# Gathers of the experts' rows that add onto the residual stream as they land, and one gating moved to VectorE

**Profile.** One profiled execution on the slowest core, in us unless ns is written; L12 is line 12 of the kernel. 1 busy time (PEld: TensorE's weight loads), 2 busy tenths in 40 slices (PEclk: granted clock), 3 DMA queues, 4 the chain that ended last, 5 costly groups with the idle time before them and its releaser, 6 DMA issues.

```text
span 752.3 us, 7867 instructions
## 1 busy us (share of the span) xinstructions
PE 671.3 (89%) x2740; PEld 377.9 (50%) x2740; DVE 367.0 (49%) x797; ACT 169.2 (22%) x416; POOL 141.1 (19%) x152
## 2 busy tenths in 40 slices
PE   3899999999999999989997989993999999999920
PEld 2343573355556555767776445552444444444410
DVE  3226533414556542698875357687133322333247
ACT  6001200011211211355454222221022111221123
POOL 1042100122022010203222100001133222332061
PEclk9999999999999999999999989995899999999955
DMA  8999808512140030400002494002599999999268
GB/s 290 387 279 326 312 3 304 173 65 91 28 149 21 20 134 1 169 1 1 1 31 82 171 375 181 28 29 85 180 356 363 337 365 355 352 369 346 100 219 311
DMA packets 63347, 138.95 MB, mean 185 GB/s; under 512 B 4710, under 2 KB 11230, under 8 KB 63316
## 3 DMA queue, kind: packets, MB, share of 16 engines
q1 hardware_dynamic: 52344, 109.80, 41.3%
q0 software_dynamic: 5568, 16.68, 6.3%
q10 hardware_dynamic: 5404, 12.06, 4.1%
HBM read 123.75 MB, written 14.74 MB: 184 GB/s over the span
## 4 chain that ended last, share of the span: by engine, by line
PE 77%; DVE 9%; issue 4%; DMA 4%; ACT 2%; POOL 1%; SPq 1%; ACTq 1%; DVEq 0%; POOLq 0%
PE PS L1563 23%; PE PS L1919 15%; PE PS L1934 7%; PE PS L1790 6%; PE PS L1555 5%; PE PS L1706 3%; PE PS L1779 2%; PE PS L1594 2%; DMA PR<-in_w_ada 2%; DMA PR<-scratch_mod 1%; PE PS L1687 1%; PE PS L1504 1%; DVE stat L1177 1%; PE PS L1655 1%; PE PS L1912 1%
## 5 line engine op out<-in xcount | busy, mean ns | idle before, releaser
L1563 PE MATMUL PS<-RING,hT 128*128 128x512 f32 x400 | 179.3, 595 | 0.8 <-DVE hT L994 0.8
L1919 PE MATMUL PS<-PR,RING 128*128 128x512 f32 x256 | 115.1, 603 | 0.4 <-DVE RING L1418 0.4
L1563 PEld LDWEIGHTS PS<-RING,hT 128*128 128x128 f32 x400 | 72.8, 190 | 84.5 <-issue 83.8
L1919 PEld LDWEIGHTS PS<-PR,RING 128*128 128x128 f32 x256 | 48.1, 193 | 56.6 <-issue 54.7
L1790 PE MATMUL PS<-RING,hT 128*128 128x512 f32 x160 | 73.7, 608 | 0.0
L652 POOL TENSOR_TENSOR RING<-RING,PR 128x1024 f32<-128x1024 f32 x16 | 37.9, 2371 | 131.7 <-ACT RING L912 124.0
L1934 PE MATMUL PS<-PR,RING 128*128 128x512 f32 x128 | 57.6, 592 | 0.0
L1423 DVE SCALAR_TENSOR_TENSOR RING<-RING,HM,PS 128x256 f32<-128x256 f32 x16 | 7.7, 480 | 79.0 <-ACT RING L907 79.0
L1790 PEld LDWEIGHTS PS<-RING,hT 128*128 128x128 f32 x160 | 29.8, 194 | 31.5 <-issue 31.4
L1706 PE MATMUL PS<-RING,hT 128*128 128x256 f32 x160 | 36.9, 385 | 0.6 <-ACT TMP L840 0.6
L1934 PEld LDWEIGHTS PS<-PR,RING 128*128 128x128 f32 x128 | 23.7, 190 | 26.8 <-issue 26.8
(11 more groups left out here) (334 smaller groups left out, 950.9 us busy)
## 6 DMA issues: line engine op xcount, KB each, us to landing
PR<-in_w_gate_up SPq DMA_DIRECT2D x16, 2048.0 KB, 10.1
PR<-in_w_ada SPq DMA_DIRECT2D x20, 1024.0 KB, 10.6
PR<-in_w_down SPq DMA_DIRECT2D x16, 1024.0 KB, 11.0
RING<-in_w_in SPq DMA_DIRECT2D x14, 1024.0 KB, 7.5
scratch_y<-RING ACTq DMA_DIRECT2D x16, 512.0 KB, 7.2
RING<-in_w_out SPq DMA_DIRECT2D x4, 1024.0 KB, 6.2
TMP<-scratch_gfr SPq DMA_DIRECT2D x10, 256.0 KB, 7.6
scratch_h<-HM SPq DMA_DIRECT2D x5, 512.0 KB, 2.6
```

The source lines that it names most:

```text
L1563: last = mm(PS[:, bank, :], hTv[:, k, t * P:(t + 1) * P], ring[:, ci % 2, k, :], start=(k == 0), stop=(k == KD - 1))
L1919: last = mm(PS[:, 4 + b, :], xgT[:, b, k, :], gub[b][:, k, :], start=(k == 0), stop=(k == KD - 1))
```

**Starting point.**

| | before |
|---|---|
| time, median of 3 runs | 758.7 us (757.51 to 758.96) |
| time of the profiled execution | 754.08 us |
| its span | 752.3 us |
| PE busy | 671.3 us (89%) |
| DVE busy | 367.0 us (49%) |
| ACT busy | 169.2 us (22%) |
| POOL busy | 141.1 us (19%) |
| mean DMA rate over the span | 185 GB/s |

**Reference program.**

```python
y = jnp.zeros_like(x)
for e in range(N_EXPERTS):
    a, u = jnp.split(x @ w_gu[e], 2, axis=-1)
    y = y + comb[:, e:e + 1] * ((jax.nn.silu(a) * u) @ w_dn[e])
...
xp = xp + g2 * hierarchical_moe(h, *moe_w)      # context; the same for xs, the latent tokens
...
y_prompt = rmsnorm(xp, final_norm)
y_sample = rmsnorm(xs, final_norm)
```

**Change tried.** The gathers write into `x1` itself with an add in the transfer, first the five of expert choice 0, then the five of choice 1, each of which waits until the first one of its tile has landed. VectorE's two additions for each tile are gone, and ScalarE waits for the gathers instead. The gating of the second expert of the last pair is done by VectorE, ahead of its work on the next round's row numbers.

```diff
-            gate_y(r * PAIRS + (PAIRS - 1))
+            gate_y(r * PAIRS + (PAIRS - 1), (0,))
...
-            for t in range(NT):
-                for j in range(2):
-                    pool.indirect_dma_start(out=ypick[t][j], out_offset=None, in_=scratch["y"],
-                                            in_offset=bass.IndirectOffsetOnAxis(ap=slot[:, 2 + j, t:t + 1], axis=0)
-                                            ).then_inc(pick_in[t], 16)
+            for j in range(2):
+                for t in range(NT):
+                    if j == 1:
+                        pool.wait_ge(pick_in[t], r * 32 + 16)
+                        pool.sem_inc(pool_turn, 1)
+                    pool.indirect_dma_start(out=x1[:, t, :], out_offset=None, in_=scratch["y"],
+                                            in_offset=bass.IndirectOffsetOnAxis(ap=slot[:, 2 + j, t:t + 1], axis=0),
+                                            compute_op=ALU.add).then_inc(pick_in[t], 16)
...
-                    act.wait_ge(y_sum, r * NT + (t + 1))
+                    act.wait_ge(pick_in[t], r * 32 + 32)
...
+            dve.wait_ge(g2_ready[1], r * PAIRS + (PAIRS + 1))
+            dve.wait_ge(yo_ready[1], r * PAIRS + (PAIRS + 1))
+            V.tensor_tensor(yo[:, 1, :], yo[:, 1, :], gate2[:, 1, :], ALU.mult).then_inc(y_gated[1], 1)
...
-                if t < NT:
-                    dve.wait_ge(pick_in[t], r * 32 + 32)
-                    y0, y1 = ypick[t]
-                    rstep(V.tensor_tensor(y0, y0, y1, ALU.add))
-                    V.tensor_tensor(x1[:, t], x1[:, t], y0, ALU.add).then_inc(y_sum, 1)
```

More of the change, by code:

```diff
@@ L344, in build_body @@
     y_gated = [sem(f"y_gated{b}") for b in range(2)]
-    y_sum = sem("y_sum")
     fnorm_loaded = sem("fnorm_loaded")
@@ L644, in gather, with gate_y @@
                                         ).then_inc(xg_in[b], 16)
-        def gate_y(it):
-            for b in range(2):
+        def gate_y(it, experts=(0, 1)):
+            for b in experts:
                 pool.wait_ge(g2_ready[b], it + 2)
@@ L1406, in _ @@
         base = n[0]
-        PER_ROUND = 4 + 2 * NT
+        PER_ROUND = 4 + NT
         with dve.Fori(0, n_rounds) as r:
```

**After the run.** The edit cost 1.7% of the run time.

| | before | after |
|---|---|---|
| time, median of 4 runs each | 758.11 us | 768.78 us (764.16 to 773.48) |
| ratio after to before | | 1.0171, 95% interval 1.0119 to 1.0223 |
| time of the profiled execution | 754.08 us | 769.3 us |
| its span | 752.3 us | 767.5 us |

The kernel became slower, by 1.7% or about 13 us (0.0171 x 758.11), with an interval of 9 to 17 us. The ratio is not the quotient of the two medians, which are 10.7 us apart; that lies inside the interval too. The two profiled spans differ by 15.2 us. The first thing to settle is how much of that belongs to the change.

What follows compares the result with a forecast made beforehand. The full DMA engines bound the tail: ten accumulating gathers from about 724 us land near 756, plus about 7 us gives about 763, some 10 us later. Cut to 7 us later, the forecast was 766 us, range 753.5 to 771.

Steps and rivals of the forecast that it cites:

- like a second read: In the ten gathers, adding also reads the destination; if that counts like the first read, 28.7 us instead of 14.3.
- a little less than double: Estimated cost of an accumulating gather against a plain one, shown by no row; makes the kernel 7 us later.
- the break-even of 1.25: Accumulating gather's cost, about 1.25 times a plain one, at which the change neither gains nor loses.
- the full price: Second read counted like the first: last gather lands near 756, kernel ends at about 763, some 10 us later.
- its own cut of 3 to 4 us: Lowering of the slowdown from some 10 us to 7 us, by estimating the second read a little less than double.
- The 3 us: Outputs of earlier tiles between the gathers, moving the last gather's landing from near 753 to near 756.
- VectorE's work: Last gating 1.23 us instead of 2.34, first gather about 1.1 us earlier; last tile's additions, 1.23 and 1.24 us, leave the chain.
- The prediction's other side: Add rides free in the gathers: kernel ends 4 to 5 us earlier, about 754 us; chance of faster 0.29.
- the last 7 us: Norm, scaling and store of the last tile, from 745.3 to the span's end at 752.3, about 7 us.

Runs made afterwards that it cites:

- all four kernels with adds: The changed kernel (768.78 us), and it with waits taken out (769.2 us), add in five gathers alone (762.72 us), or last gating back on GpSimd (766.45 us).

**Why the prediction was right in direction and too small.**

**The main cause.** An add in the gather makes it hold the DMA engines nearly twice as long, where they were the full resource already. The packets of GpSimd's queue at the end of the kernel took 17.5 us of all 16 DMA engines without adds, 24.0 with the add in five of ten gathers and 30.0 with it in all ten, for the same bytes. While accumulating gathers ran, full engines moved about 210 GB/s, where the same gathers without the add moved 307 to 415 GB/s. With the add alone taken out, and order, waits and VectorE's gating kept, the kernel took 753.0 us, 0.5% less than the kernel before the change instead of 1.7% more; the tail, from ScalarE's last copy out of PSUM to the end, fell from 47.8 to 34.5 us, against 36.9 us before the change. With the add in five of ten gathers it took 762.72 us, in between.

**Right: the add falls on the DMA engines, like a second read.** The prediction priced the second read like the first, 28.7 us for ten gathers where plain ones take 14.3, and then took a little less than double. Measured in time of the 16 engines, an accumulating gather took about 2.7 us and a plain one about 1.45, 1.9 times (worked out from the 30.0 and 17.5 us, each of which holds two plain gathers more). The gathers that waited for the DMA engines were issued 2.47 us apart (739.11, 741.58, 744.05 us), 512 KB at 212 GB/s, against 1.43 us at 366 GB/s: 1.7 times. Both are well over the break-even of 1.25 that the prediction named. At the full price its sum has the last data at 756 us, 3 us of that for other transfers in between; with its own cut of 3 to 4 us, at 752 to 753. The data came at 756.8 us, which is 752.5 without the 4.3 us that the profiled execution had lost ahead of the changed code. The 3 us were about due as well: 6.43 MB moved from the first gather's issue to that moment, the ten gathers are 5.24 MB of it, and the other 1.2 MB take an estimated 2.9 us at 414 GB/s.

In the Trainium skill, DMA: Bandwidth & Descriptors, section "SDMA does more than copy", an add is listed among the operations of a DMA engine, one that reduces two streams elementwise. The trace agrees in so far as full engines give half of the 414 to 419 GB/s that plain transfers get right behind. It does not show the destination's read itself, and no run here tells it from a slow adder.

**Right in part: VectorE's work.** The gating took 1.24 us on VectorE for 2.34 on GpSimd, and the first gather came 1.16 us sooner after ScalarE's last copy. Together with the new order and without VectorE's additions, this was worth 2.4 us of tail in the kernel without adds. The prediction's other side, an add that costs nothing, was to end 4 to 5 us earlier; that kernel took 3.5 us less than the kernel before (753.0 against 756.52). The additions did leave the chain that the profile draws, but the end of the kernel did not hang on them, as the next step shows.

**The step that failed: the last 7 us.** The prediction took the time from the last tile's data to the end of the span, 7 us for norm, scaling and store, into its sum unchanged. It measured 10.7 to 10.8 us in all four kernels with adds. These 3.7 us make the difference between the forecast, 7 us later (766 from 758.7), and the 10.9 us by which the tail grew. The size was wrong because the path was: the last tile does not end this kernel. GpSimd does. Behind the ten gathers it issues two plain ones with the rows for a possible next round, waits until they have landed, and closes with a DRAIN. These rows (the closing instructions of GpSimd's queue, POOLq, and SyncE's, SPq: ns min/median/max, first and last start in us) are from the kernel before and then from the kernel after:

```profile
L85 POOLq EVENT_SEMAPHORE  x2: 17/17/17, 752.1 to 752.2; - x2
L85 POOLq DRAIN  x1: 5458/5458/5458, 746.6 to 746.6; - x1
L85 SPq DRAIN  x1: 7/7/7, 751.1 to 751.1; - x1
```

```profile
L85 POOLq EVENT_SEMAPHORE  x2: 17/17/17, 767.3 to 767.4; - x2
L85 POOLq DRAIN  x1: 5458/5458/5458, 761.8 to 761.8; - x1
L85 SPq DRAIN  x1: 7/7/7, 764.6 to 764.6; - x1
```

SyncE closes when the last tile's output is stored, at 751.1 and 764.6 us; GpSimd's DRAIN goes on for another 1.0 and 2.7 us, and the span ends 0.2 us behind it. The DRAIN took 5,458 ns in all six profiles, with adds or without. What moved is its start, the landing of the two gathers: 1.3 us after ScalarE's start on the last tile before (746.6 and 745.3 us), 5.0 us after it in the changed kernel (761.8 and 756.8), for they now come behind ten dear gathers and share the engines with the outputs. From ScalarE's last copy to the DRAIN's start it is 31.2 us before and 42.1 after: the whole 10.9 us. An estimate agrees: 12.2 us more engine time on GpSimd's queue (17.8 us before the change, 29.6% of the 60 us from 715 to 775, and 30.0 after, 50.0%), less the 1.2 us earlier start, is 11.0. A kernel without the two gathers was not run.

**What would have been luck.** No row supported the cut from 10 to 7 us, though the data came where it put it. Without the cut the sum would have met the 10.9 us by two errors that cancel: the last data 3.5 us too late, and the end after it 3.7 us too early.

**Not the cause.** GpSimd waited 3.1 us for first gathers to land. With a second buffer for the second gather, and so no such wait, the kernel still took 769.2 us, since the issues then only queued longer at full engines.

**What to carry to other kernels.**

An operation moved off an engine into the transfer is paid by the DMA engines, so look first at whether they are full in that stretch, and read their GB/s beside their busy share: here the accumulating transfers kept the share at 1.0 and cut the rate from 307 to 415 GB/s to about 210. VectorE was busy for nearly all of the stretch in which it added (2.96 of 3 us from 740 to 743), and still its additions, 2.5 us a tile, were worth little, since the end did not wait for them; the adds that replaced them cost 1.25 us of all 16 DMA engines for each of ten gathers. Before a sum takes over a last stretch unchanged, find what closes the span: the chain in the profile ends with the last computing instruction, and here a queue's own wait and DRAIN came behind it.

**What was not expected of the hardware.**

An indirect gather with an add took GpSimd 1.55 us to issue instead of 0.94, in every profile with adds, at the same number of packets (5,568 on the software queue before and after). GpSimd's closing DRAIN took 5.46 us in all six profiles, so that 5.7 us of the span lay behind GpSimd's last wait. And unchanged code ahead of the change reached the same instruction up to 5.3 us apart in different executions, so a change in the tail is better read from a mark just ahead of it than from two whole spans.
